# A hybrid decoder layer on eight cores: all projection ahead of the attention, and score pairs handled 1024 columns wide

## The chip, the cores and the metric

One Trainium2 chip, all 8 cores in one launch. Each core takes one half (4096 tokens) of one of the four sequences, with the 2048 tokens before it recomputed as context; there is no exchange between the cores. The metric is the device time in microseconds of the slowest core. Engines: PE is TensorE (its weight loads are the row PEld), DVE is VectorE, ACT is ScalarE, POOL is GpSimd, SP is SyncE, which issues most of the DMAs.

## What is computed

The reference, cut to one layer:

```
a = RMSNorm(x);  [u | q | k | v] = a @ w_in          # D = 1024, four parts of 512
A = per-group linear map of (trailing mean of u over 2/4/8/16 tokens minus u)
B = 8-head attention on RMS-normed q, k with a T5 bias; three (window, dilation)
    patterns (128,1), (512,4), (2048,16), combined by their softmax sums
h = x + concat(A, B) @ w_out
y = h + relu(RMSNorm(h) @ w_up)^2 @ w_down           # D_FF = 4096
```

## The kernel before, in words

A planner (`make_plan`) writes one list of steps, and each engine's program walks through that list and issues its own part of every step, with semaphore waits between engines. So the order of the list is the order of every engine's queue.

**Projection.** A core has 12 blocks of 512 tokens: blocks 0 to 3 are context (k and v, a little u), blocks 4 to 11 are its own. An own block has 16 groups of 8 matmuls 128x512 (`proj_group`, PE L804), each evacuated by DVE (L1111 for q and k, L1103 for v, L1086 for u). A q or k group is squared on ACT (L956), summed over the head by one matmul (L810), turned into a factor by an Ln and an Exp on ACT (L962, L964) and multiplied (DVE L1123 for q, POOL L1245 for k); SP stores it to DRAM (`ksc`, `qsc`, `vsc`). The pooling mixer runs as windows on DVE and POOL (`window_a`, `window_b`, POOL L1263) and four matmuls (L816). Each block also has its token norm: squares of x (ACT L942, or POOL L1238 for late blocks), 8 matmuls (L777).

**Attention.** 16 head halves (`H`; c = 1 for the first 2048 own tokens, c = 2 for the second) of 24 units each give 384 units, taken two at a time (`attention`, 192 pairs). A unit is a 128x512 score tile: 4 matmuls 128x128 (step `S`, PE L842) into bank 2 or 3 of PSUM, an exponential 128x512 (ACT L989) into `PTr`, a product with the exponentiated bias table (DVE L1172) into `PT`, and 4 or 8 matmuls (step `PV`; L871, L880, L883) that accumulate in banks 4 to 7. The PV of a pair stands behind the scores of the next pair. After units 15 and 23 of a head, ACT takes Ln of the sums (L998) and DVE copies the numerators (L1183); for the second head of a pair of heads four Exp (ACT L1003) and four products (POOL L1270) give the output tiles, which SP stores to `mixs`.

K, q and v of a pair of heads come from DRAM (`pair_loads`): K has two buffers, but the v tiles `X1` and `X2` have one, so each part of the next heads' v is loaded when the last PV that reads it is done, and is read again 4 to 10 pairs of units later.

**Fill.** Between the scores of a pair and the PV of the pair before, the planner puts other work for PE. In the kernel before, own blocks 4 to 7 and 6 groups of block 8 are projected first; the other 58 groups of blocks 8 to 11 are the fill of attention steps 0 to 166. From step 194 on the fill is the output projection and MLP (`mlp_item`: L892 for w_out, L905 up, L914 down, each item 8 matmuls 128x512) up to item ("u", 3, 20, 0), which is the cut; what is left runs alone behind the attention. Weight tiles come through a ring of 12 (SP L1395). The fill uses PSUM banks 0 and 1.

**Conversions.** The MLP's weights are first cast to bf16 in DRAM by 18 DMAs that POOL issues (2 for w_out, 8 for w_up, 8 for w_down; L1275 to L1279). In the kernel before all stand between attention steps 2 and 220.

## Time and profile before

| | us |
|---|---|
| three runs | 1718.23, 1720.83, 1910.72 |
| median of the three | 1720.83 |
| span of the profiled execution, slowest core (core 5) | 1718.6 |
| spans of the eight cores | 1697.6 to 1718.6 |
| PE busy in that span | 1569.9 (91%) |

The span runs from the first to the last instruction of the core. The run's own time is not listed beside its profile; the median of the three runs lies 2.2 us above the span, which is taken as what lies around it. A busy time is the sum of an engine's instruction durations; PE's durations overlap where matmuls follow each other, so the start-to-start time is the one to use for its pace.

### The profile page before, as it was taken

The page shows a single profiled execution, that of the slowest core. Times are in us where ns is not written, and L with a number is a line of the kernel's source. Part 1 is how long each engine was busy: PE and PEld are TensorE (multiplying, and loading weights), DVE is VectorE, ACT ScalarE, POOL GpSimd, SP SyncE. Part 2 cuts the span into 40 slices and gives each one's busy share as a digit, 9 for nine tenths or more (in the row PEclk, how much of TensorE's full clock was granted, in tenths as well). Part 3 has the DMA queues.
Part 4 walks back from the last instruction along what each step waited for, and adds up shares of the span by engine and source line. Part 5 has one row for each costly group of instructions (what it writes and reads, how often), then busy time and mean ns, then how long its engine had stood idle before and what let it go on. Part 6 is the DMA issues. An engine that isn't in the chain of part 4 may idle for free.

```text
span 1718.6 us, 31855 instructions; the slowest of 8 cores (1697.6 to 1718.6 us)
## 1 busy us (share of the span) xinstructions
PE 1569.9 (91%) x10256; PEld 803.1 (47%) x10256; DVE 819.1 (48%) x1297; ACT 684.7 (40%) x1181; POOL 223.0 (13%) x194
## 2 busy tenths in 40 slices
PE   3999997877877759999899999999999999999999
PEld 1444444545545534555455555544444444444444
DVE  2477764868767544444434544453332332333320
ACT  2757855655666534334432543341131131221220
POOL 1324453333333100000000000010000000000000
PEclk8989998988999879999999999999999999999999
DMA  8885359896945897767665774556766766666553
GB/s 181 180 182 126 111 133 192 161 170 126 198 133 173 232 120 237 223 188 215 172 221 148 207 231 151 170 178 179 219 189 176 227 178 178 225 174 183 172 160 116
DMA packets 167838, 306.57 MB, mean 178 GB/s; under 512 B 36608, under 2 KB 74624, under 8 KB 164800
## 3 DMA queue, kind: packets, MB, share of 16 engines
q1 hardware_dynamic: 161104, 272.61, 54.0%
q0 software_dynamic: 5280, 31.61, 13.3%
q8 instruction: 91, 1.49, 0.4%
q14 instruction: 67, 0.55, 0.1%
q10 hardware_dynamic: 1296, 0.31, 0.1%
HBM read 290.93 MB, written 64.01 MB: 207 GB/s over the span
## 4 chain that ended last, share of the span: by engine, by line
PE 80%; DMA 6%; issue 3%; ACT 3%; DVE 3%; SPq 2%; POOL 1%; another core or an unknown queue 1%; DVEq 0%; ACTq 0%; POOLq 0%
PE ps L914 26%; PE ps L905 25%; PE ps L804 13%; PE ps L892 6%; PE ps L842 4%; DMA arena<-wup_bf 2%; ACT arena L989 2%; PE ps L777 1%; DMA arena<-xT 1%; PE ps L871 1%; PE ps L883 1%; DMA ksc<-arena 1%; PE ps L880 1%; PE ps L810 1%; SPq L1356 1%
## 5 line engine op out<-in xcount | busy, mean ns | idle before, releaser
L905 PE MATMUL ps<-arena 128*128 128x512 bf16 x2048 | 455.6, 382 | 13.1 <-DMA arena<-wup_bf 13.1
L914 PE MATMUL ps<-arena 128*128 128x512 bf16 x2048 | 459.3, 380 | 0.0
L804 PE MATMUL ps<-arena 128*128 128x512 bf16 (+1 forms) x1280 | 307.1, 390 | 30.3 <-DVE arena L1111 13.9
L905 PEld LDWEIGHTS ps<-arena 128*128 128x128 bf16 x2048 | 199.6, 98 | 248.5 <-issue 20.6
L1204 DVE TENSOR_TENSOR arena<-arena 128x512 bf16<-128x512 f32 x256 | 182.9, 716 | 272.2 <-ACT arena L1023 272.0
L914 PEld LDWEIGHTS ps<-arena 128*128 128x128 bf16 x2048 | 199.4, 98 | 234.2 <-issue 3.1
L1023 ACT ACTIVATE arena<-ps 128x512 f32<-128x512 f32 x256 | 153.0, 598 | 362.4 <-PE ps L905 356.4
L1172 DVE TENSOR_TENSOR arena<-arena 128x512 bf16<-128x512 bf16 x384 | 203.4, 544 | 141.0 <-ACT arena L989 126.8
L989 ACT ACTIVATE arena<-ps 128x512 bf16<-128x512 f32 x384 | 208.0, 594 | 145.9 <-PE ps L842 137.3
L804 PEld LDWEIGHTS ps<-arena 128*128 128x128 bf16 x1280 | 124.8, 101 | 180.9 <-issue 61.6
L842 PE MATMUL ps<-arena 128*128 128x128 bf16 x1536 | 132.1, 229 | 18.6 <-ACT arena L989 10.3
L892 PE MATMUL ps<-arena 128*128 128x512 bf16 x512 | 124.0, 387 | 11.7 <-DMA arena<-mixs 11.6
L1011 ACT ACTIVATE arena<-arena 128x512 f32<-128x512 f32 x64 | 40.4, 631 | 234.1 <-DVE arena L1188 202.2
L1270 POOL TENSOR_TENSOR arena<-arena 128x512 bf16<-128x512 f32 x32 | 44.0, 1383 | 582.2 <-ACT arena L1003 582.0
L1188 DVE TENSOR_TENSOR arena<-ps,arena 128x512 f32<-128x512 f32 x64 | 44.2, 690 | 157.3 <-PE ps L892 157.3
L842 PEld LDWEIGHTS ps<-arena 128*128 128x128 bf16 x1536 | 104.6, 122 | 25.5 <-issue 24.9
L1209 DVE TENSOR_TENSOR arena<-ps,arena 128x512 f32<-128x512 f32 x64 | 44.2, 690 | 146.9 <-PE ps L914 146.9
L1245 POOL TENSOR_TENSOR arena<-arena 128x512 bf16<-128x512 f32 x48 | 66.0, 1381 | 180.8 <-ACT arena L964 155.2
L892 PEld LDWEIGHTS ps<-arena 128*128 128x128 bf16 x512 | 50.2, 99 | 72.4 <-issue 16.9
L1111 DVE TENSOR_TENSOR arena<-ps,arena 128x512 f32<-128x512 f32 x80 | 66.7, 841 | 23.8 <-PE ps L804 23.3
L1263 POOL TENSOR_TENSOR arena<-arena 128x262 f32<-128x262 f32 (+3 forms) x48 | 60.1, 1251 | 132.6 <-DVE arena L1134 128.3
L956 ACT ACTIVATE arena<-arena 128x512 bf16<-128x512 f32 x80 | 49.9, 625 | 46.3 <-DVE arena L1111 46.2
(72 smaller groups left out, 976.1 us busy)
## 6 DMA issues: line engine op xcount, KB each, us to landing
arena<-wup_bf SPq DMA_DIRECT2D x256, 256.0 KB, 3.3
arena<-wdn_bf SPq DMA_DIRECT2D x256, 256.0 KB, 3.3
arena<-wo_bf SPq DMA_DIRECT2D x64, 256.0 KB, 3.2
arena<-xT SPq DMA_DIRECT2D x8, 2048.0 KB, 9.1
out<-arena SPq DMA_DIRECT2D x64, 256.0 KB, 2.4
arena<-vsc SPq DMA_DIRECT2D x72, 192.0 KB, 5.0
arena<-vsc SPq DMA_DIRECT2D x16, 768.0 KB, 7.7
arena<-xT POOLq DMA_DIRECT2D x22, 512.0 KB, 10.4
```

The source lines that it names most:

```text
L804: t = e.matmul(o, lhsT=lhsT, rhs=rhs, start=kt == 0, stop=kt == 7)
L842: t = e.matmul(o, lhsT=lhsT, rhs=rhs, start=True, stop=True)
L892: t = e.matmul(bank(k["bank"]), lhsT=wring[k["wt"] % NW][:, j, :], rhs=mixb[:, j, :], start=j == 0, stop=j == 7)
L905: t = e.matmul(bank(k["bank"]), lhsT=wring[k["wt"] % NW][:, j, :], rhs=cT[:, j, :], start=j == 0, stop=j == 7)
L914: t = e.matmul(bank(k["bank"]), lhsT=wring[k["wt"] % NW][:, j, :], rhs=ffT[:, 8 * q + j, :], start=q + j == 0, stop=q == 3 and j == 7)
L989: e.activation(out=PTr[i % 4], in_=bank(b), func=AF.Exp).then_inc(S["mb%d" % b], 1)
L1023: e.activation(out=rl[k["u"] % 2], in_=bank(k["bank"]), func=AF.Relu).then_inc(S["mb%d" % k["bank"]], 1)
L1111: e.tensor_tensor(out=o, in0=x, in1=y, op=ALU.mult).then_inc(S["mb%d" % bk], 1)
L1172: e.tensor_tensor(out=PT[i % 4].rearrange("p (a b) -> p a b", a=2), in0=PTr[i % 4].rearrange("p (a b) -> p a b", a=2), in1=bass.AP(tab.ten ...
L1204: e.tensor_tensor(out=ffT[:, k["f"], :], in0=r, in1=r, op=ALU.mult).then_inc(S["ff"], 1)
L1245: e.tensor_tensor(out=zs[z % 5].rearrange("p (a r) -> p r a", r=4), in0=r4(raw[z % 4]), in1=r4(rsqk[z % 2]), op=ALU.mult).then_inc(S["z_mu ...
L1263: e.tensor_tensor(out=d, in0=a, in1=c, op=ALU.add).then_inc(S["w_b"], 1)
```

## The change

1. All own blocks (4 to 11) are projected before the attention, all in the same order of groups, with their squares of x on ACT. 
2. For the first 204 units (102 pairs, the first half and 6 pairs of the second) the attention has no fill (`alone` = 204). (A step number in the code is a unit number.) There the scores of a pair go to two neighbouring banks, alternately 2,3 and 0,1; one exponential 128x1024 and one bias product 128x1024 serve both units; and the PV of a pair stands behind the scores of the second pair after it.
3. The products that make the output tiles (step `OY`) move from POOL to DVE.
4. 12 of the 18 conversions are issued during the projection of blocks 4 to 11, the other 6 at attention steps 24 to 144.
5. The residual and the first weights of the MLP are loaded at steps 121 to 167 (before: 162 to 178); the fill with MLP items starts at step 204 (before: 194). The cut is the same.

The diff, cut to its core:

```
-    return b % 2 if b < 8 else 0
+    return b % 2 if b < NBLK - 1 else 0
...
+CONV_AT = {b: (2, 10) if b % 2 else (6,) for b in range(4, NBLK)}
...
+    for at16 in CONV_AT.get(b, ()):
+        put(at16 / 16, lambda: convert(P))
...
-def attention(P, pend, loads, fill, conv_at):
+def attention(P, pend, loads, fill, conv_at, alone):
...
-            bank = 2 + i % 2
-            use = P.bump("mb%d" % bank)
+            two = i < alone
+            bank = (2 + i) % 4 if two else 2 + i % 2
+            use = P.total.get("mb%d" % bank, 0) if two else P.bump("mb%d" % bank)
...
-        for i in ((idx - 2, idx - 1) if idx >= 2 else ()):
+        upto = idx - 2 if idx < alone - 2 else idx
+        for i in range(done, max(done, upto)):
...
-    for b in range(4, 8):
-        for i, t in enumerate(block_thunks(P, pend, b, "act" if b < 7 else "pool")):
+    for b in range(4, NBLK):
+        for i, t in enumerate(block_thunks(P, pend, b, "act")):
             t()
...
-            if b == 7 and i == 14:
+            if b == 8 and i == 5:
                 assert not tab
                 for ld in [x for x in loads if x[0] == 0]:
...
-    proj = [t for b in range(8, 12) for t in block_thunks(P, pend, b, "pool")]
-    for t in proj[:6]:
-        t()
...
-    fill = spread(proj[6:], 0, 166)
-    fill += [(160, kv_end), (161, early), (162, some_weights), (166, some_weights), (170, lambda: load_resid(P, 0)), (174, some_weights), (178, some_weights), (190, joined)] + spread(items[:cut], 194, 386)
-    fill.sort(key=lambda x: x[0])
-    attention(P, pend, loads, fill, tuple(range(2, 122, 10)) + (132, 196, 202, 208, 214, 220))
+    fill = [(1, early), (121, lambda: load_resid(P, 0)), (131, some_weights), (143, some_weights), (155, some_weights), (167, some_weights), (197, joined)]
+    fill += spread(items[:cut], 204, 386)
+    attention(P, pend, loads, fill, (24, 48, 72, 96, 120, 144), 204)
...
-                e.activation(out=PTr[i % 4], in_=bank(b), func=AF.Exp).then_inc(S["mb%d" % b], 1)
...
+                if k["two"]:
+                    e.activation(out=PTr2[i // 2 % 2], in_=ps[:, (b - 1) * 512:(b + 1) * 512], func=AF.Exp).then_inc(S["wx"], 1)
...
+                    ew.wait_ge(S["wx"], i // 2 + 1)
+                    if i >= 4:
+                        ew.wait_ge(S["pv"], i - 3)
+                    e.tensor_tensor(out=PT2[i // 2 % 2].rearrange("p (a b) -> p a b", a=4),
+                                    in0=PTr2[i // 2 % 2].rearrange("p (a b) -> p a b", a=4),
+                                    in1=bass.AP(tab.tensor, tab.offset, [list(tab.ap[0]), [0, 4], [1, 256]]),
+                                    op=ALU.mult).then_inc(S["p_mul"], 1)
```

A score, an exponential or any other writer of banks 0 to 3 that comes behind a wide pair waits for the wide exponential's semaphore `wx` as well.

PE in the first half of the attention, the kernel before (L842 scores, L871, L880 and L883 the PV of three patterns, L804 a projection group, L810 a head sum):

```order
L804 MATMUL ps<-arena 128x512 x8
L880 MATMUL ps<-arena 128x2x32 x16
L842 MATMUL ps<-arena 128x128 x8
L804 MATMUL ps<-arena 128x512 x8
L883 MATMUL ps<-arena 128x128 x8
L842 MATMUL ps<-arena 128x128 x8
L810 MATMUL ps<-arena,bones 128x512
L880 MATMUL ps<-arena 128x2x32 x16
L842 MATMUL ps<-arena 128x128 x8
L804 MATMUL ps<-arena 128x512 x8
L883 MATMUL ps<-arena 128x128 x8
```

The same place in the changed kernel, where L855 is the scores, and L884, L893 and L896 are the PV:

```order
L855 MATMUL ps<-arena 128x128 x8
L893 MATMUL ps<-arena 128x2x32 x16
L855 MATMUL ps<-arena 128x128 x8
L896 MATMUL ps<-arena 128x128 x8
L855 MATMUL ps<-arena 128x128 x8
L893 MATMUL ps<-arena 128x2x32 x16
L855 MATMUL ps<-arena 128x128 x8
L896 MATMUL ps<-arena 128x128 x8
L855 MATMUL ps<-arena 128x128 x8
```

The projection groups and head sums no longer stand between the units; between two score groups there is only the PV of the pair two before.

ACT at the end of a head in the first half, before (L989 the exponential of one unit, L956, L962, L964 and L968 of the projection, L998 the Ln of the sums, L1003 the Exp of an output tile):

```order
L989 ACTIVATE arena<-ps 128x512 x2
L956 ACTIVATE arena<-arena 128x512
L989 ACTIVATE arena<-ps 128x512 x2
L968 ACTIVATE arena<-ps,small 128x512 x2
L998 ACTIVATE arena<-ps 64x4x128 x2
L989 ACTIVATE arena<-ps 128x512 x2
L962 ACTIVATE arena<-ps,small 128x512
L964 ACTIVATE arena<-arena 128x512
L956 ACTIVATE arena<-arena 128x512
L1003 ACTIVATE arena<-arena 128x512
L989 ACTIVATE arena<-ps 128x512 x2
L1003 ACTIVATE arena<-arena 128x512
L989 ACTIVATE arena<-ps 128x512 x2
```

In the changed kernel, over nearly a whole pair of heads (L1011 the wide exponential, L1022 the Ln, L1027 the Exp of an output tile):

```order
L1011 ACTIVATE arena<-ps 128x1024 x6
L1022 ACTIVATE arena<-ps 64x4x128 x2
L1011 ACTIVATE arena<-ps 128x1024 x4
L1022 ACTIVATE arena<-ps 64x4x128 x2
L1011 ACTIVATE arena<-ps 128x1024 x8
L1022 ACTIVATE arena<-ps 64x4x128 x2
L1011 ACTIVATE arena<-ps 128x1024
L1027 ACTIVATE arena<-arena 128x512
L1011 ACTIVATE arena<-ps 128x1024
L1027 ACTIVATE arena<-arena 128x512
```

ACT has only the exponentials and the endings of the heads left there, one exponential for two units.

POOL's queue from the middle of the attention's first half, before (L1270 output products, L1245 k products, L1279 conversions of w_down, L1263 windows):

```order
L1270 TENSOR_TENSOR arena<-arena 128x16x4x8 x2
L1245 TENSOR_TENSOR arena<-arena 128x4x128
L1263 TENSOR_TENSOR arena<-arena 128x2x131 x2
L1263 TENSOR_TENSOR arena<-arena 128x2x2x131 x2
L1263 TENSOR_TENSOR arena<-arena 128x8x130
L1263 TENSOR_TENSOR arena<-arena 128x4x128
L1270 TENSOR_TENSOR arena<-arena 128x16x4x8 x4
L1279 DMA wdn_bf<-w_down 32x16384 x5
L1270 TENSOR_TENSOR arena<-arena 128x16x4x8 x16
```

The end of POOL's queue in the changed kernel (L1306 windows, L1288 k products, L1314 conversions of w_down):

```order
L1306 TENSOR_TENSOR arena<-arena 128x2x131 x2
L1306 TENSOR_TENSOR arena<-arena 128x2x2x131
L1314 DMA wdn_bf<-w_down 32x16384
L1306 TENSOR_TENSOR arena<-arena 128x2x2x131
L1306 TENSOR_TENSOR arena<-arena 128x8x130
L1306 TENSOR_TENSOR arena<-arena 128x4x128
L1288 TENSOR_TENSOR arena<-arena 128x4x128 x4
L1314 DMA wdn_bf<-w_down 32x16384 x6
```

The last six conversions stand directly behind block 11's last k products, with no other POOL instruction and no wait between them.

## Rows read from the trace of the kernel before

**Rows 1.** Windows: stretch, length, busy us (x instructions) of each engine, clock, DMA share, GB/s
```profile
203.20:235.70 32.50, 32.29 (x150) 14.58 (x149) 20.98 (x24) 23.61 (x39) 20.30 (x15) 1.00 0.43 110
...
260.00:565.00 305.00, 237.53 (x2479) 151.46 (x2479) 211.94 (x326) 183.82 (x333) 95.20 (x78) 0.90 0.77 168
565.00:650.00 85.00, 55.78 (x462) 32.40 (x459) 39.48 (x69) 32.67 (x60) 7.72 (x9) 0.79 0.91 171
650.00:1137.00 487.00, 474.73 (x3634) 257.63 (x3632) 227.09 (x397) 195.41 (x348) 18.72 (x14) 0.99 0.65 194
1137.00:1719.00 582.00, 577.45 (x2682) 261.77 (x2680) 189.25 (x277) 112.34 (x186) 3.02 (x2) 1.00 0.62 183
```

**Rows 2.** Timeline of PE, 236 to 262 us: start, length, instructions, idle before
```profile
235.74 1.89 PE L777 MATMUL ps<-arena,onesm 128*128 128x512 bf16 x8
...
237.69 10.52 PE L804 MATMUL ps<-arena 128*128 128x512 bf16 x48
...
260.58 1.01 PE L842 MATMUL ps<-arena 128*128 128x128 bf16 x8 [6.11 <-DMA arena<-qsc]
```

**Rows 3.** Windows of the scores alone (L842): PE, PEld, clock, DMA share, GB/s
```profile
244.00:565.00 321.00, 66.02 (x736) 51.68 (x736) 0.90 0.77 168
```

**Rows 4.** Windows of the projection groups alone (L804), same columns
```profile
244.00:565.00 321.00, 130.94 (x508) 49.63 (x506) 0.90 0.77 168
```

**Rows 5.** Timeline of all engines, 505 to 520 us
```profile
506.66 1.09 ACT L989 ACTIVATE arena<-ps 128x512 bf16<-128x512 f32 x2
...
517.27 0.61 PE L883 MATMUL ps<-arena 128*128 128x128 bf16 x8
...
517.71 0.61 PE L842 MATMUL ps<-arena 128*128 128x128 bf16 x8
...
517.98 1.07 ACT L998 ACTIVATE arena<-ps 64x512 f32<-64x512 f32 x2 [1.25 <-PE ps L883]
```

**Rows 6.** Groups of instructions by shape, 640 to 850 us (POOL nearly idle)
```profile
L989 ACT ACTIVATE arena<-ps 128x512 bf16<-128x512 f32 x72 | 39.0, 594 | 27.5 <-PE ps L842 25.8
...
L1172 DVE TENSOR_TENSOR arena<-arena 128x512 bf16<-128x512 bf16 x72 | 30.3, 424 | 27.7 <-ACT arena L989 24.4
...
L1003 ACT ACTIVATE arena<-arena 128x512 f32<-128x512 f32 x6 | 3.8, 632 | 0.0
```

**Rows 7.** The same groups, 290 to 560 us (POOL busy)
```profile
L1172 DVE TENSOR_TENSOR arena<-arena 128x512 bf16<-128x512 bf16 x160 | 105.6, 684 | 37.4 <-ACT arena L989 33.7 <-issue 0.8 <-PE ps L883 0.7
...
L962 ACT ACTIVATE arena<-ps,small 128x512 f32<-128x512 f32 x25 | 17.4, 697 | 3.2 <-POOL arena L1245 3.1
```

**Rows 8.** DMA, 244 to 565 us: queues (packets, MB, share of 16 engines), issues, landing
```profile
q1 hardware_dynamic: 28098, 37.73, 41.9%
q0 software_dynamic: 1200, 15.73, 35.0%
...
arena<-vsc SPq DMA_DIRECT2D x39, 192.0 KB, 5.9
```

**Rows 9.** DMA queues and issues, 565 to 650 us
```profile
q0 software_dynamic: 240, 5.24, 53.3%
...
wdn_bf<-w_down POOLq DMA_DIRECT2D x5, 1024.0 KB, 34.1
```

**Rows 10.** Timeline of PE, 543 to 660 us
```profile
582.50 7.33 PE L892 MATMUL ps<-arena 128*128 128x512 bf16 x24 [6.28 <-DMA arena<-mixs]
...
606.60 1.06 PE L871 MATMUL ps<-arena 128*128 128x64 bf16 x16
607.47 1.04 PE L842 MATMUL ps<-arena 128*128 128x128 bf16 x8
...
647.31 5.62 PE L905 MATMUL ps<-arena 128*128 128x512 bf16 x16 [9.62 <-DMA arena<-wup_bf]
```

**Rows 11.** Window in the mixed stage, columns as in rows 1
```profile
525.00:530.00 5.00, 3.25 (x40) 2.25 (x40) 3.65 (x6) 2.26 (x4) 0.65 (x1) 1.00 0.23 79
```

**Rows 12.** Timeline of PE at the end of the attention
```profile
1140.17 2.10 PE L905 MATMUL ps<-arena 128*128 128x512 bf16 x9
```

77 lines of the change are left out of this document (52 added, 25 removed).

## The prediction

> **What bounds the kernel now.** I read the windows by stage first. One own block of projection, blocks 6 to 7, takes 32.5 us with PE busy 32.29 and the clock at 1.00 [rows 1]: PE sets that stage. From 650 us to the end PE is busy 474.73 of 487 and 577.45 of 582 us: PE sets those too, and nothing in them can shrink but work. What is loose lies between: from 260 to 565 us, attention with projection as fill, PE is busy 237.53 of 305 us at a mean clock of 0.90, and from 565 to 650 us, the start of the MLP, 55.78 of 85 us at 0.79 [rows 1]. No engine is full there, DMA is at 0.77 and 0.91. So the chain score, exponential, product, PV and the DMAs set these two stages. The PE timeline then shows the waits one by one: 6.11 us for the first q, and in the MLP's start 6.28 us for the mixed input and 9.62 us for an up weight [rows 2, 10].
>
> A full clock pair of units costs PE little: a PV group starts 0.44 us before the score group behind it (517.27 to 517.71), and a score group has the same 8 matmuls [rows 5]; I take 0.46 + 0.45 = 0.91 us. At the lower level (1.2 GHz) the PV takes 0.87 (606.60 to 607.47) [rows 10], so a pair costs about 1.72.
>
> **The change, stage by stage.** I put the changed kernel on the time axis of the profiled execution (span 1718.6).
>
> *Start of block 8.* The row at 237.69 is 48 matmuls, the last three groups of block 7 and the first three of block 8, each 1.73 us: block 8 begins at 242.9 [rows 2]. Up to there the order of block 7's groups changes and its squares go from POOL to ACT. ACT is busy 23.61 of 32.5 us [rows 1], so four squares of 1 us fit. Cost 0.
>
> *Projection of blocks 8 to 11 alone.* Three blocks at 32.3 and a last one without the norm of a next block (8 matmuls, 1.7): 3 x 32.3 + 30.5 = 127.4. The attention begins at 370. The conversions that now lie here: 15.73 MB of the software queue take 35.0% of 321 us, 7.1 us per MB [rows 8], and 1.5 conversions of 1 MB per block add 10.7 us of DMA, 0.33 of a block. With the 0.43 of rows 1 that is 0.76: they fit, at no cost to PE. If not, x arrives late and PE pays some us per block; I keep up to 8 in the range. The first loads of k, q and v stand in block 8, over 100 us early, so the 6.11 us wait goes.
>
> *Attention without fill, 102 pairs.* Candidates for its pace:
> - PE: 102 x 0.91 = 93 us.
> - DVE: POOL idle, a 512 product takes 424 ns, POOL busy 684 [rows 6, 7]. 1024 wide is not in the trace; from no extra time to twice the quiet one it lies between 424 and 848 ns, and POOL beside it would make up to 1.37. POOL is idle in this stage, so I take 0.7, nearer the quiet double. Copies and output products add an estimated 0.3 per pair: 1.0 us, 102 us.
> - ACT: two exponentials back to back take 1.09 us [rows 5], one alone 0.594 [rows 6]. One of 1024 must lie between 0.59 and 1.19; the 1.09 hold two fixed parts, so I take 1.0. A head has 4 Ln at 0.54 [rows 5]: 34 up to unit 204, 18 us. 16 Exp of 632 ns [rows 6] are 10. Block 11's tail (4 pool outputs, 3 head factors, 10 activations of 0.69 [rows 7]) is 7. Sum 102 + 18 + 10 + 7 = 137 us.
> ACT is the highest. Does the chain let it run? With two pairs in flight a score group waits for the exponential two before: 0.45 + 0.2 to drain + 1.0, about 1.8 us in two periods of 1.3. A PV stands two score groups behind its own, 2.6 us, and needs 0.2 + 1.0 + 0.7 and three semaphores, about 2.2. Yes, so 137.
>
> *DMA in that stage.* It becomes the near rival. Six conversions are issued at once (POOL's rows end in x6 with no wait), and five took 53.3% of 85 us, 45 us, each landing after 34.1 (median) [rows 9]: six are 54. Four pairs of heads load 4.96 MB each (K 1.05, q 0.52, v 3.39 by the sizes in the code); with output tiles, 12 weights and a residual that is 27 MB, at 3.57 us per MB (41.9% of 321 us for 37.73 MB) [rows 8] 96 us. Sum 150 us of all sixteen engines in a stage of about 137 to 160. A part of v is freed at PV 20 of a head and read at unit 4 of the next, 4 pairs or 5.2 us later; such a load lands after 5.9 us under load [rows 8]. So I charge 16 us of waits (four pairs of heads, more for the first, beside the conversions) and 3 for a slow clock behind them. From 0 to 50 is possible. Stage: 137 + 19 = 156; unit 204 is reached at 526.
>
> *MLP with attention.* Left from there to the attention's end are 244 items and 90 pairs: 244 x 1.727 + 90 x 0.91 + 1 = 504 us. Before, unit 204's scores start at 607.47 [rows 10] with 8 items done, and the attention ends at 1140.17 [rows 12]: 532.7 us for 236 items and 90 pairs, 490. That is 43 us of waits and slow clock. Between 565 and 650 PE is idle 29.2 us [rows 1]; with the 6.28 and smaller waits ahead of unit 204 taken off I put 17 behind it (9.62 of it in one wait [rows 10]) and 5 for the slow matmuls that follow each: 22, while five conversions and a 2 MB load were in the DMA queues. These 22 go, since no conversion is left and the weights are loaded by unit 167. The 20 later ones stay. New here is the start that lay before 607 until now: the wait for the mixed input (6.28, [rows 10]) with 3 of slow clock, some 3 for the norm, and a few us as the ring fills: 16. So 504 + 20 + 16 = 540; end at 1066.
>
> *Tail.* Unchanged, 1718.6 - 1140.2 = 578.4 us. Span 1644.4, and 2.2 for what lies around it: 1647 us, 4.3% below the median of 1720.8. Checked the other way: the attention stage gives about 52 and the MLP's start 22.
>
> **A rule that speaks against the change.** The trace shows the clock at 1.00 in a stretch where PE is busy only 3.25 of 5 us [rows 11], and a slow group behind the pauses of 6.28 and 9.62 us (24 matmuls in 7.33 us, 16 in 5.62, where the quiet pace is 0.216 each) [rows 10]. The Trainium skill, "TensorE: Matmul & The Clock Gate", section "A second HAM failure mode: psum-queue depth-cycling", says that cycling through PSUM banks with small idle gaps between matmul groups can make the clock go back and forth. This stage would do just that, with PE busy about 0.7. By that rule the forecast falls to rival 2; the row speaks for the full clock.
>
> **Rivals.**
> 1. *DMA becomes the bound of the new stage.* 150 us of work at the share of 0.77 that the mixed stage reached [rows 1] takes 195 us instead of 156: 39 more, 1686. For it: the sum above, and single buffers for v. Against: much of it (conversions) is not waited for. 16%.
> 2. *The clock stays low or pairs don't overlap.* At 1.2 GHz PE needs 102 x 1.72 = 175, with tail and waits 201: 45 more, 1692. Without a clock change the pace of before bounds it: 321 us minus 130.9 of projection groups [rows 4] for 736 / 8 = 92 pairs [rows 3] is 2.07 us per pair, 211 us, 1702. Against: low clock keeps PE full, which has raised it each time. 12%.
> 3. *Slower.* Every reload of v comes late. If the conversions and the 5 MB of each pair of heads make three waits of 11 us each in all four pairs of heads (the part freed at PV 20, the long pattern, the last groups), that is 132 instead of 16: 1763. DVE adds to it, since an output product that waits for a store now stands in front of the bias products. It decides from 74 us above my stage (230 us), 18 more per pair of heads; from there the kernel is slower than before. For it: a median landing of 34.1 us where the queues were full [rows 9], against 5.9 [rows 8]. Against: only the first two pairs of heads meet the conversions. 6%.
> 4. *Better.* No wait in the stage and a smooth start: 1647 - 19 - 10 = 1618. 11%.
>
> **How the numbers follow.** The forecast has 55%; its own range is 1630 to 1672. The range for 8 in 10 goes from 1616 (rival 4) to 1705 (rivals 1 and 2). A difference of 2% is about what a measurement of this kernel tells from none, here below 1686.4. Under it lie the forecast, rival 4 and half of rival 1 with a part of 2: 0.77. Within 2%: the rest of 1 and 2: 0.17. Slower: rival 3, 0.06.
>
> **What would show it.** Block spacing 32 us up to block 11 and scores from 370; the wide exponential near 1.0 us and ACT over 85% busy between 370 and 526 with the clock at 1.00; DVE's wide product near 0.7; waits on v under 5 us each; unit 204 at 526; no weight wait of 9 us after it; then 540 and 578. It is wrong if the stage takes over 190 us, if conversions stretch the blocks, or if the MLP's start still loses 40 us.

## The result, and the profile after

| | before | after |
|---|---|---|
| median | 1720.9 us (13 runs) | 1728.4 us (13 runs) |
| ratio after / before | | 1.004, 95% interval 1.0026 to 1.0053 |
| span of the profiled execution, slowest core | 1718.6 us | 1726.8 us |

The forecast was 1647 us. The changed kernel is 0.4% slower than before, so some 82 us of span are missing. (In some executions the cores of one die have a lower granted clock and take longer, up to 1938 us here; the ratios leave those out.)

The windows of the changed kernel, cut at its own stages, with the columns of [rows 1]:

```profile
175.00:262.00 87.00, 87.00 (x399) 39.16 (x398) 58.62 (x80) 66.53 (x105) 41.45 (x39) 0.99 0.88 146
262.00:325.00 63.00, 44.27 (x180) 18.60 (x178) 29.61 (x40) 27.53 (x42) 15.59 (x15) 0.81 0.98 208
325.00:400.00 75.00, 75.00 (x350) 33.96 (x348) 55.23 (x74) 47.59 (x75) 33.30 (x28) 1.00 0.64 118
403.00:600.00 197.00, 120.46 (x2131) 109.74 (x2132) 107.04 (x149) 130.53 (x158) 6.88 (x9) 0.84 0.78 173
600.00:650.00 50.00, 30.89 (x258) 19.14 (x255) 23.10 (x41) 16.03 (x28) 0.00 (x0) 0.73 0.36 98
650.00:1138.00 488.00, 478.07 (x3596) 258.09 (x3595) 238.41 (x409) 193.56 (x346) 0.00 (x0) 0.99 0.64 193
1138.00:1727.00 589.00, 584.63 (x2741) 265.79 (x2739) 193.17 (x284) 115.82 (x192) 0.00 (x0) 1.00 0.62 183
```

What to see: from 175 to 262 us the projection runs at full PE (87.00 of 87 us, over two and a half blocks). Then come 63 us in which PE is busy only 44.27 while the DMA share is 0.98, and the attention stage, 120.46 of 197 us at a clock of 0.84. Behind 650 us PE is as full as in [rows 1]. The PE timeline puts times on it (start, length, instructions, idle time before and who ended it):

```profile
244.39 1.89 PE L784 MATMUL ps<-arena,onesm 128*128 128x512 bf16 x8
...
280.69 0.59 PE L827 MATMUL ps<-arena,poolw 128*128 128x512 bf16 x1 [10.24 <-DVE arena L1168]
...
318.80 0.58 PE L819 MATMUL ps<-arena,bones 128*128 128x512 bf16 x1 [8.49 <-ACT arena L973]
...
403.53 0.88 PE L855 MATMUL ps<-arena 128*128 128x128 bf16 x8 [0.79 <-DVE arena L1135]
...
480.79 1.19 PE L893 MATMUL ps<-arena 128*128 128x64 bf16 x16 [20.92 <-DMA arena<-vsc]
...
614.46 5.85 PE L907 MATMUL ps<-arena 128*128 128x512 bf16 x19 [11.16 <-DMA arena<-mixs]
...
1147.91 0.61 PE L896 MATMUL ps<-arena 128*128 128x128 bf16 x8
```

L784 is the norm sum of block 8; [rows 2] have it at 235.74. L855 are the scores, L893 the PV of the middle pattern, L907 the output projection, whose first group opens the MLP. The scores start at 403.53, the score of unit 204 stands at 600.0, and the last PV of the attention ends at 1148. The stage from the first score to the point where PE stops before the first L907 group (614.46 - 11.16) is 199.8 us long; it is the measure of all runs below and is called the stage there. All these times are those of core 4, the slowest. Over the eight cores the first score comes at 397.4 to 405.1 us (median 400.6), and the stage is 189.5 to 200.8 us long (median 198.0).

Where the 82 us are, against the forecast:

| piece | forecast | measured | missing |
|---|---|---|---|
| norm sum of block 8 | 235.7 | 244.4 | 8.7 |
| from there to the first score | 134.3 | 159.1 | 24.8 |
| first score to unit 204 | 156 | 196.5 | 40.5 |
| unit 204 to the end of the attention | 540 | 548 | 8 |
| tail | 578.4 | 578.4 | 0 |

(The forecast's 134.3 is 370 less the 235.7 at which [rows 2] have the norm sum.)

**The projection.** What stops PE at 280.69 is seen in the other engines, 262 to 282 us:

```profile
262.46 0.32 SPq L1341 DMA_DIRECT2D qsc<-arena  x1
...
278.12 0.75 DVE L1147 SCALAR_TENSOR_TENSOR arena<-arena,small 128x512 bf16<-128x512 f32 x1 [11.91 <-DMA ksc<-arena]
...
280.33 0.32 SPq L1362 DMA_DIRECT2D arena<-ksc  x1
```

A q product (DVE L1147) writes one of five staging tiles and must wait until the store of five tiles ago (`ksc`) has landed: 11.91 us. PE waits behind DVE. SP issues nothing between 262.46 and 280.33: the first load of K stands in its queue with a wait for all stores of the blocks before, and the last of these, a `qsc` store, was issued just ahead. The chain of waits has this landing as one piece, and 20 us later another one, behind the first loads that SP issues from 280 to 295 us:

```profile
262.46 17.74 DMA qsc<-arena
...
300.71 14.90 DMA qsc<-arena
```

Two such waits are seen on two of the eight cores only (4 and 5). The other six have none at 280 us and a single one of 19 to 23 us at 313 to 321 us: the same loss, in one piece.

The same staging wait, 10.58 us on DVE, stands behind the 9.87 us of PE at 171.55. Around it one cast of w_out is under way, and `ksc` stores take 24.1 us to land (before, in the same stretch and without a cast, 5.7):

```profile
q0 software_dynamic: 336, 2.10, 59.6%
q1 hardware_dynamic: 1906, 2.38, 34.5%
...
ksc<-arena SPq DMA_DIRECT2D x2, 128.0 KB, 24.1
```

**The attention stage.** The two new instructions are as forecast, and so is the engine order. Groups of instructions by shape, 500 to 550 us, a stretch with few waits:

```profile
L1011 ACT ACTIVATE arena<-ps 128x1024 bf16<-128x1024 f32 x36 | 36.0, 1023 | 5.8 <-PE ps L855 5.1 <-issue 0.2
L1199 DVE TENSOR_TENSOR arena<-arena 128x1024 bf16<-128x1024 bf16 x36 | 25.0, 697 | 14.1 <-ACT arena L1011 8.4 <-PE ps L884 3.0 <-PE ps L896 1.4
L855 PE MATMUL ps<-arena 128*128 128x128 bf16 x288 | 22.9, 222 | 3.9 <-ACT arena L1011 3.9
...
L1225 DVE TENSOR_TENSOR arena<-arena 128x512 bf16<-128x512 f32 x5 | 6.5, 1304 | 0.0
```

The exponential 128x1024 takes 1.02 us (the forecast had 1.0), the product 0.70 (0.7). What the stage waits for are loads (the DMA view, 413 to 470 us; columns of [rows 9]):

```profile
q0 software_dynamic: 258, 5.83, 93.9%
q1 hardware_dynamic: 299, 0.42, 3.9%
...
wdn_bf<-w_down POOLq DMA_DIRECT2D x6, 1024.0 KB, 39.3
arena<-vsc SPq DMA_DIRECT2D x2, 768.0 KB, 33.3
arena<-vsc SPq DMA_DIRECT2D x3, 192.0 KB, 35.0
```

POOL issued six casts at 412.76 in one go. For 57 us the software queue holds 93.9% of the sixteen engines, and everything that SP issues gets 3.9%: 0.42 MB. Loads of v take 33 to 40 us to land (5.9 in [rows 8]), and PE waits 20.92 us at 480.79 for one of them.

### The profile page after: what moved, and what is told of

It reads as the page before. It is cut to its first block, busy times and chain, and to the rows that moved or that the text cites. A ratio compares the mean times of both kernels' runs of the same rounds, so it can differ in the third digit from the quotient of the medians.

```text
span 1726.8 us, 31025 instructions; the slowest of 8 cores (1705.2 to 1726.8 us)
## 1 busy us (share of the span) xinstructions
PE 1557.4 (90%) x10256; PEld 804.9 (47%) x10256; DVE 798.3 (46%) x1227; ACT 694.7 (40%) x1095; POOL 148.2 (9%) x146
## 4 chain that ended last, share of the span: by engine, by line
PE 78%; DMA 9%; issue 3%; ACT 3%; DVE 3%; SPq 3%; DVEq 0%; POOL 0%; ACTq 0%; POOLq 0%
PE ps L931 25%; PE ps L922 24%; PE ps L811 12%; PE ps L907 7%; PE ps L855 4%; DMA qsc<-arena 2%; DMA ksc<-arena 2%; PE ps L884 1%; PE ps L893 1%; DMA arena<-vsc 1%; PE ps L896 1%; DMA mixs<-arena 1%; DMA arena<-mixs 1%; DMA arena<-w_in 1%; ACT arena L1011 1%
## 5 line engine op out<-in xcount | busy, mean ns | idle before, releaser
L931 PEld LDWEIGHTS ps<-arena 128*128 128x128 bf16 x2048 | 199.1, 98 | 233.4 <-issue 0.9
L811 PE MATMUL ps<-arena 128*128 128x512 bf16 (+1 forms) x1280 | 295.9, 383 | 3.1 <-DVE arena L1083 3.1
L1247 DVE TENSOR_TENSOR arena<-arena 128x512 bf16<-128x512 f32 x256 | 177.0, 693 | 246.2 <-ACT arena L1047 246.2
L855 PE MATMUL ps<-arena 128*128 128x128 bf16 x1536 | 132.1, 233 | 15.3 <-ACT arena L1011 7.4
L907 PE MATMUL ps<-arena 128*128 128x512 bf16 x512 | 123.3, 386 | 18.4 <-DMA arena<-mixs 16.1
L1013 ACT ACTIVATE arena<-ps 128x512 bf16<-128x512 f32 x180 | 97.4, 592 | 77.9 <-PE ps L855 73.8
L1011 ACT ACTIVATE arena<-ps 128x1024 bf16<-128x1024 f32 x102 | 102.1, 1023 | 63.9 <-PE ps L855 58.3
L1207 DVE TENSOR_TENSOR arena<-arena 128x512 bf16<-128x512 bf16 x180 | 75.0, 424 | 87.6 <-ACT arena L1013 77.9
L855 PEld LDWEIGHTS ps<-arena 128*128 128x128 bf16 x1536 | 106.1, 123 | 19.1 <-issue 18.9
L1199 DVE TENSOR_TENSOR arena<-arena 128x1024 bf16<-128x1024 bf16 x102 | 71.1, 701 | 88.2 <-PE ps L893 39.2
L893 PE MATMUL ps<-arena 128*128 128x64 bf16 x1024 | 45.7, 200 | 54.0 <-DMA arena<-vsc 35.3
L907 PEld LDWEIGHTS ps<-arena 128*128 128x128 bf16 x512 | 49.8, 99 | 78.6 <-issue 23.7
L1288 POOL TENSOR_TENSOR arena<-arena 128x512 bf16<-128x512 f32 x48 | 65.7, 1373 | 122.3 <-ACT arena L981 102.8
```

The source lines that it names most:

```text
L811: t = e.matmul(o, lhsT=lhsT, rhs=rhs, start=kt == 0, stop=kt == 7)
L855: t = e.matmul(o, lhsT=lhsT, rhs=rhs, start=True, stop=True)
L907: t = e.matmul(bank(k["bank"]), lhsT=wring[k["wt"] % NW][:, j, :], rhs=mixb[:, j, :], start=j == 0, stop=j == 7)
L931: t = e.matmul(bank(k["bank"]), lhsT=wring[k["wt"] % NW][:, j, :], rhs=ffT[:, 8 * q + j, :], start=q + j == 0, stop=q == 3 and j == 7)
L1011: e.activation(out=PTr2[i // 2 % 2], in_=ps[:, (b - 1) * 512:(b + 1) * 512], func=AF.Exp).then_inc(S["wx"], 1)
L1013: e.activation(out=PTr[i % 4], in_=bank(b), func=AF.Exp).then_inc(S["mb%d" % b], 1)
```

## Experiments

Three questions: is it the casts at all; is it when and where they are issued, or how they are packed; and what of it is due to the wide form. The theories that met: the time of the sixteen DMA engines is what is short, and casts take it wherever they stand (theory B in what follows); only the burst of six casts issued at once does the harm; a queue of large packets holds back the loads (theory H). All ratios are to the kernel before, on the same chip.

| label | ratio (95%) | median us | first score | stage | first score, 8 cores | stage, 8 cores |
|---|---|---|---|---|---|---|
| the change | 1.004 (1.0026-1.0053) | 1728.4 | 403.5 | 199.8 | 400.6 | 198.0 |
| e1_no_conv | 0.9748 (0.9701-0.9796) | 1675.9 | 389.7 | 164.4 | 385.9 | 154.7 |
| e1b_before_no_conv | 0.9853 (0.9829-0.9878) | 1688.8 | 254.8 | | 254.2 | |
| e2_paced | 1.0028 (1.0004-1.0053) | 1725.8 | 398.6 | 194.7 | 398.0 | 191.3 |
| e3_store_waits | 1.0048 (1.0031-1.0065) | 1725.1 | 397.1 | 202.3 | 397.2 | 200.4 |
| e4_paced_spread | 0.9977 (0.993-1.0025) | 1721.2 | 384.4 | 187.4 | 377.6 | 188.1 |
| e5_narrow | 1.0071 (1.0046-1.0095) | 1727.7 | 403.2 | 197.5 | 399.9 | 198.1 |
| e6_pieces_8k | none | 1809.0 | 457.7 | 211.0 | 453.4 | 211.1 |
| e7_pieces_2k | 1.0003 (0.9984-1.0022) | 1717.3 | 401.4 | 193.9 | 396.7 | 187.4 |
| e18_pieces_all_engines | 1.0028 (1.0016-1.004) | 1719.9 | 399.7 | 199.1 | 399.7 | 192.2 |
| e11_conv_late | 0.9973 (0.9958-0.9987) | 1714.1 | 402.0 | 161.6 | 399.0 | 158.9 |
| e10_conv_moved | 0.9926 (0.9895-0.9956) | 1705.2 | 401.5 | 162.0 | 392.1 | 158.6 |
| e12_conv_moved_narrow | 0.9953 (0.9931-0.9976) | 1711.2 | 386.3 | 171.5 | 391.4 | 161.7 |
| e13_before_paced | 0.9931 (0.9906-0.9955) | 1706.6 | 256.4 | | 254.4 | |
| e14_no_conv_spread | 0.9705 (0.9682-0.9729) | 1665.1 | 375.3 | 165.5 | 375.8 | 159.2 |
| e15_conv_early_mlp | 0.987 (0.9835-0.9904) | 1698.5 | 391.0 | 161.8 | 386.3 | 160.2 |
| e17_small_packets | 0.9914 (0.989-0.9938) | 1702.6 | 389.9 | 161.8 | 387.6 | 157.2 |
| e19_best_pieces_all | 0.9856 (0.9835-0.9877) | | 388.1 | 158.9 | 381.4 | 155.6 |

Medians are over all runs of a kernel and the chips differ, so the ratio is what is compared. The ratio of e19 rests on two runs, 1688.6 and 1690.5 us, and its median is left out; e6 has no ratio, its runs lie from 1788 to 1994 us. First score and stage are those of the slowest core of the one profiled execution; the last two columns have the median of its eight cores, which moves less. Cores of one execution lie up to 23 us apart in the first score and up to 17 us in the stage, so a difference of less than some 10 us between two slowest cores says little. The profiled execution of e4 (1700.8 us) is the fastest of its ten, that of e13 (1699.7) of its seven.

**Without the casts (e1_no_conv, e1b_before_no_conv).** The up and down tiles are read from the cast w_out blocks, and 16 of the 18 casts are left out, in the changed kernel and in the kernel before. What the MLP computes is then not the reference's; the reads stay the same in number and size, but no longer wait for a cast. So these two runs price the casts together with those waits:

```
-                    src = wup_bf[m // 4].rearrange
+                    src = wo_bf[m // 4 % 2].rearrange
...
-                elif i < 10:
-                    e.dma_start(out=wup_bf[i - 2], in_=w_up[i - 2]).then_inc(S["conv_u"], 16)
-                else:
-                    e.dma_start(out=wdn_bf[i - 10], in_=w_down[i - 10]).then_inc(...)
```

> The changed kernel with 16 of its 18 conversions left out (only w_out is cast; the up and down tiles are read from the two cast blocks of w_out, so the reads stay the same in number and size, and the MLP's values are not the reference's). Theory A (what was lost is waiting behind bursts in the DMA queues: the conversions and the first 7 MB of attention loads): the blocks run 32 us apart to the end, the attention begins near 375 instead of 403, the wait of 20.9 us and the four of 4 to 7 us in 420 to 480 go, the stage takes about 150, time 1635 to 1655. Rival B (sheer DMA work, wherever it stands): also faster, but V loads still late in every pair of heads, 1665 to 1690. Rival C (the pairs' own chain sets a pace near 1.9 us): stage stays over 185, 1690 or more.

> The kernel before with the same 16 conversions left out and the same reads in place of the up and down tiles. It prices them in the old order. If the conversions cost both kernels alike (about 50 us, as in the changed one without them), this is near 1668; if the old order hid them better, because they stood apart from each other and beside slower attention, it is 1680 to 1700, and then the changed order without conversions is the faster of the two.

Measured: the casts cost the changed kernel 0.0292 of the ratio, 50 us, and the kernel before 0.0147, 25 us. The 1676 us fall in the range of e1's rival B, with loads of v still late (waits of 3.5 to 7.4 us), and not in that of theory A. Without them the changed order is 1.1% faster than the order before (0.9748 / 0.9853), so the change does give something. The forecast's 156 us run to unit 204, which stands 3.3 us ahead of the end of the stage (600.0 and 603.3 in the change), so they are 159 by this measure, and 164.4 is near them (154.7 in the median of the cores). In the projection a wait of 10.5 us at 306, behind the burst of first loads, stays.

**The burst (e2_paced).** Each cast waits for the PV count of its place, so POOL issues the six one by one:

```
+                if k["pv"]:
+                    ew.wait_ge(S["pv"], k["pv"])
```

> The changed kernel with each of the last six conversions held back on POOL until the PV that the planner had placed ahead of it is done (units 24, 48, ... 144), nothing else. Theory A (burst): the 41 us of waits between 420 and 488 shrink to about 12, some waits of 2 to 4 us appear later: 1695 to 1705. Rival B (sheer DMA work of the stage): the waits are only spread, 1715 to 1727. Rival D (conversions held back reach into the MLP's start): over 1727.

```profile
450.61 1.01 PE L893 MATMUL ps<-arena 128*128 128x64 bf16 x16 [10.72 <-DMA arena<-vsc]
...
495.94 1.01 PE L893 MATMUL ps<-arena 128*128 128x64 bf16 x16 [10.14 <-DMA arena<-vsc]
...
555.02 1.01 PE L893 MATMUL ps<-arena 128*128 128x64 bf16 x16 [13.84 <-DMA arena<-vsc]
```

The stage gains 5 us (7 in the median of the cores), and the ratio moves by no more than its interval. In place of the single wait of 20.92 us stand these three and one of 6.3 us with no DMA named. The theory that the burst of casts does the harm falls: spread out, six casts take nearly as much.

**The stores and first loads (e3_store_waits, e4_paced_spread).** In e3 the loads for the first heads wait for the stores counted at the start of block 8 and not for those just issued:

```
+            if b == 8 and i == 0:
+                first_total = dict(P.total)
...
-                    emit_load(P, ld[1], ld[2])
+                    emit_load(P, ld[1], ld[2], first_total)
```

> The changed kernel, but the first loads of k, q and v wait only for the stores issued by the end of block 7 (all that they read), not for those of block 8 issued just ahead of them. Theory A: SP no longer stands 17.7 us at the first k load with the stores of block 8 queued behind it, so the 10.2 us idle of PE at 270 to 280 and the slow clock behind it go, while the 8.5 us at 310 stay because 7 MB of loads still stand ahead of the stores: about 1714. Rival B: DMA is full anyway, the store lands as late and PE waits the same: 1724 to 1729.

Core 5, the slowest here, has no wait at 280 and one of 16.20 us at 313.53. That alone shows little, since six cores of the change look like this too; over the cores the wait there is 16 to 19 us, where it was 19 to 23, and the whole is not faster (1714 us had been expected, 1725 came). Leaving out the wait for the newest stores gives back a few us at most: the burst of loads is still there. In e4 the loads are also issued one at a time, one every five groups of the projection, together with the pacing of e2:

```
-            if b == 8 and i == 5:
+            if b >= 8 and (b * 16 + i - 133) % 5 == 0 and b * 16 + i >= 133:
...
-                for ld in [x for x in loads if x[0] == 0]:
+                for ld in [x for x in loads if x[0] == 0][:1]:
```

> The changed kernel with the last six conversions held back to their units, the first loads waiting only for stores up to block 7, and those first loads spread one by one over blocks 8 to 11 instead of 7 MB at once; the conversions' packets stay at 22 KB. Theory A (bursts): the projection's waits of 10.2 and 8.5 us go, first score near 380, time 1695 to 1705. Theory H: the first part goes too (no burst of loads), but the attention keeps its waits of 10 us behind each conversion: first score near 382, stage 195, time 1705 to 1715.

Its window over the stretch that lost most:

```profile
262.00:325.00 63.00, 62.37 (x289) 27.88 (x288) 41.77 (x60) 43.79 (x67) 27.36 (x25) 1.00 0.99 183
```

PE is busy 62.37 of 63 us (62.1 to 63.0 on all eight cores, 39.7 to 44.3 in the change), though the DMA share is 0.99: it was not the full engines that stopped PE here but the burst, ahead of stores and x. One wait of 4.37 us is left at 346.71, beside the one near 170, and the first score comes at 384.4, 19 us earlier (23 in the median of the cores). e15 below has the same projection and gains less: 14 us in the median, with waits of up to 12 us left on some cores. So the repairs win back 14 to 23 us of the projection, and the stage keeps 187 us: the casts are still in it. The ratio of 0.9977 can't be told from the kernel before, and the median of 1721 us lies outside both ranges that had been expected. But eight of its ten runs fall into two lots, four from 1701 to 1707 and four from 1721 to 1725 us, and the profiled one is of the first. What sets them apart stays open, so the 19 us are shown for the first lot only.

**The wide form (e5_narrow, e12_conv_moved_narrow).** Two exponentials and two products of 512 in place of one of 1024, with the pairs, banks and waits as they are (the exponentials are shown, the product is split in the same way):

```
-                    e.activation(out=PTr2[i // 2 % 2], in_=ps[:, (b - 1) * 512:(b + 1) * 512], func=AF.Exp).then_inc(S["wx"], 1)
+                    e.activation(out=PTr[i % 4 - 1], in_=bank(b - 1), func=AF.Exp)
+                    e.activation(out=PTr[i % 4], in_=bank(b), func=AF.Exp).then_inc(S["wx"], 1)
```

> The changed kernel with two exponentials of 512 and two products of 512 in place of the wide ones, same waits, same order. If width matters in this stage: ACT 1.09 instead of 1.02 and DVE 0.75 to 0.85 instead of 0.70 per pair over 102 pairs, up to 8 us in stretches without a DMA wait: 1729 to 1736. If the stage is bound by DMA waits throughout: no change, within 3 us of the changed kernel.

```profile
L1201 DVE TENSOR_TENSOR arena<-arena 128x512 bf16<-128x512 bf16 x69 | 26.3, 424 | 11.2 <-ACT arena L1012 8.1 <-PE ps L884 2.5 <-PE ps L893 0.3
...
L1011 ACT ACTIVATE arena<-ps 128x512 bf16<-128x512 f32 x35 | 21.0, 601 | 4.7 <-PE ps L855 4.2
L1012 ACT ACTIVATE arena<-ps 128x512 bf16<-128x512 f32 x35 | 21.0, 601 | 0.0
```

Two narrow exponentials take 1.20 us against 1.02, two products 0.85 against 0.70. Yet the stage is 197.5 us, no longer than with the wide form (198.1 against 198.0 in the median of the cores), since DMA sets its end: a saving of 0.18 us x 102 = 18 us on the busiest engine bought nothing there that can be seen. The ratio is 0.0031 higher, with intervals that overlap. For a stage without casts, e12 is e10 (below) with the same edit:

> The same with two exponentials and two products of 512 in place of the wide ones. With the DMA waits gone ACT is the pace of the stage: 0.07 us more per pair over 102 pairs and a little more on DVE, so 5 to 9 us slower than the kernel with moved conversions. If the pairs' pace there is set by PE and the semaphores: within 3 us.

171.5 against 162.0 us on the slowest cores, but 161.7 against 158.6 in the median of the cores: the wide form is worth about 3 us of the stage, and most of the 9.5 is which core happened to be the slowest. The ratios differ by 0.0027, and their intervals overlap. So a small gain of the wide form is likely, but not shown.

**The packets (e6_pieces_8k, e7_pieces_2k, e18_pieces_all_engines).** The view of 413 to 470 us shows 5.83 MB in 258 records on the software queue and 0.42 MB in 299 on the hardware queue, nearly as many of each, though 14 times the bytes. The Trainium skill, "DMA: Bandwidth & Descriptors", section "Queues, rings and completion order", says that each DMA engine takes turns between its queues a whole packet at a time. The rows of this stretch agree with it: nearly equal numbers of records, of very unequal size. If that were the cause (theory H), smaller packets would help. The casts are cut, first into two column halves per row:

```
+                def cut(t):
+                    return t.rearrange("p (c e) -> c p e", e=2048)
...
-                    e.dma_start(out=wdn_bf[i - 10], in_=w_down[i - 10])
+                    e.dma_start(out=cut(wdn_bf[i - 10]), in_=cut(w_down[i - 10]))
```

> The changed kernel, each conversion cut into pieces of 2048 elements (8 KB read, 4 KB written) by its access pattern; places and bytes as they were. From 413 to 470 in the changed kernel the software queue moved 258 packets with 5.83 MB and the hardware queue 299 packets with 0.42 MB. Theory H (the engines take one packet of each queue in turn, so packets of 22 KB leave the 384-byte to 6 KB packets of the v loads almost nothing): v loads land in under 15 us, the 20.9 us wait falls under 8, the stage from first score to unit 204 falls from 200 to 165 to 178, time 1690 to 1708. Theory B (sheer DMA work): the stage stays at 190 to 200, 1720 to 1730.

The kernel needs 1809 us, the worst of all: the six casts of the burst land after 83.9 us (median, issued from 466 us on) where they took 39.3. The two issued ahead of them, at 431 and 448 us, land after 52.0 us (12.6 in the change for the two at the same place). With two pieces outermost the queue held a share of only 24.3% from 413 to 470 us and was slow all the same, as if few engines worked at each cast. Both theories' ranges are missed. With eight pieces of 512 elements (e = 512):

> The same with pieces of 512 elements (2 KB read, 1 KB written). Theory H: v loads land earlier still, the conversions later; stage 160 to 175, 1685 to 1705, unless the conversions, now slow, reach into the MLP's start. Theory B: as the changed kernel or a little slower, since small packets move fewer bytes per us: 1722 to 1740.

Its 1717 us again lie between the two ranges. It is a little faster than the change, 1.0003 against 1.004 with intervals that don't touch, and the stage is 187.4 us in the median of the cores against 198.0; the v loads of 192 KB land after 16.3 us. So smaller pieces help, but by 6 us of 1728.

Eight outer pieces might still limit the engines, so e18 has the same 512 elements under an outermost dimension of 64, `"(a b) (c e) -> b c a e"` with a = 2:

> The changed kernel with all 18 conversions cut into pieces of 512 elements (2 KB read, 1 KB written), as in the run with 2k pieces, but with an outermost dimension of 64 instead of 8, so that the cut does not limit how many DMA engines share a conversion. Theory H (a queue of large packets holds the loads back, packet by packet): the share of the hardware queue between 413 and 470 us rises above the 20.2% of the first cut, conversions land no later than in the changed kernel, the first stage from the first score to the first w_out group takes 180 us or less, ratio to the kernel before 0.985 to 0.995. Theory B (the time of the sixteen DMA engines is short, whatever the packets): v tiles land sooner, but the sum of work is the same, the stage stays between 188 and 200 us and the ratio at 0.996 to 1.006.

Its DMA view, 413 to 470 us:

```profile
q0 software_dynamic: 4484, 4.53, 76.9%
q1 hardware_dynamic: 2438, 3.18, 24.5%
...
wdn_bf<-w_down POOLq DMA_DIRECT2D x3, 1024.0 KB, 73.5
arena<-vsc SPq DMA_DIRECT2D x9, 192.0 KB, 19.4
```

The part on packets came true: SP's transfers now move 3.18 MB in the time in which they moved 0.42, and loads of v land after 19.4 us, not 33 to 40. But the casts are slower: the x3 are the last three of the burst, and all six (408 to 470 us) land after 57.3 us in the median instead of 39.3. The sixteen engines are as full as before, the stage is 199.1 us (192.2 in the median of the cores) and the ratio 1.0028, no clear gain. Theory H falls as the main cause of the lost time; 6 to 11 us of the stage, and in e7 0.4% of the ratio, may be left to it. Turns between queues say who waits, and the sum of work says how long.

**The six late casts moved (e11_conv_late, e10_conv_moved).** The six are issued behind unit 202, paced:

```
-    attention(P, pend, loads, fill, (24, 48, 72, 96, 120, 144), 204)
+    attention(P, pend, loads, fill, (202, 210, 218, 226, 232, 238), 204)
```

> The changed kernel with its last six conversions moved out of the attention without fill, to units 202, 210, 218, 226, 232 and 238, each held back on POOL until the PV planned ahead of it is done; nothing else. Theory B (the stage of units 0 to 204 is short of DMA: 150 us of transfers in a stage that the engines could do in 145): with 50 us of transfers less it falls from 200 to 162 to 170 us as in the run without conversions, and the second half, at a DMA share of 0.65, takes them for 0 to 12 us: 1690 to 1705. Rival E (conversions cost the same wherever they stand, since their packets hold every other queue up): the MLP part grows by 30 us, 1718 to 1730.

```profile
579.01 8.24 PE L907 MATMUL ps<-arena 128*128 128x512 bf16 x24 [15.42 <-DMA arena<-mixs]
...
703.67 3.57 PE L907 MATMUL ps<-arena 128*128 128x512 bf16 x8 [18.23 <-DMA arena<-mixs]
```

The stage falls to 161.6 us, 38 less than in the change (39 in the median of the cores): 6.4 us per cast. But from unit 204 to the end of the attention it takes 574 us instead of 548: the next output projection waits 18.23 us for its input, where in the change it waits for none so long. 26 of the 38 us come back, and the 1714 us lie between what theory B and rival E had said. e10 adds the repairs of e3 and e4 and issues the first twelve casts two per block in blocks 6 to 11:

```
-CONV_AT = {b: (2, 10) if b % 2 else (6,) for b in range(4, NBLK)}
+CONV_AT = {b: (4, 12) for b in range(6, NBLK)}
```

> As the last, and the projection mended too: first loads wait for block 7's stores only and are spread over blocks 8 to 11; the other twelve conversions stand two to a block in blocks 6 to 11 (none in blocks 4 and 5, where the bias table is loaded). Theory B: no wait over 5 us in the projection, first score 372 to 382, stage 162 to 170, 1660 to 1680, faster than both kernels by over 2%. Rival E: conversions in the projection cost what they did, first score 390 or later, 1690 to 1715.

0.9926, 0.7% faster than the kernel before and 1.1% faster than the change; the 1660 to 1680 us that had been expected are far off. Two casts per block leave waits of 3.01, 6.87, 6.56, 1.99 and 4.19 us in the projection, and the second output projection again waits, 16.08 us. (The first score is at 401.5 here and at 386.3 in e12, whose projection is the same. The medians of the cores are 392.1 and 391.4: it is the cores that lie so far apart, not the executions.)

**Is it the order of before that was mistuned? (e13_before_paced.)** The kernel before with its last five casts paced by the PV count:

> The kernel before with its last five conversions held back to units 196 to 220 (they went out together at 595). Theory B: the 9.6 and 3.5 us waits for up weights at 630 to 647 go and the slow clock behind them, nothing else moves: 1700 to 1708. Rival E: they are waited for elsewhere, 1714 to 1720.

0.9931, with no 9.6 us wait for an up weight (the largest left there is the 6.95 us for the mixed input). So the kernel before had an easy 0.7% in that burst, and it lay in the 22 us that the prediction took for the change's own gain. It is the fairer mark for the versions below: against it the change is 1.1% slower (1.004 / 0.9931).

**What the order is worth without casts (e14_no_conv_spread).** e1 with the repairs of e3 and e4; the same casts are left out:

> The changed kernel without 16 conversions (as in the first experiment, same reads, values of the MLP not the reference's) and with the first loads waiting for block 7's stores only and spread over blocks 8 to 11. Theory F (the projection's excess over 370 is the conversions and the burst of first loads, nothing else): first score 368 to 378, stage 160, MLP as before, total 1650 to 1660. Rival G (even then something else in the projection stalls): first score 385 or later.

```profile
208.00:370.00 162.00, 162.00 (x752) 73.28 (x751) 118.39 (x157) 109.59 (x169) 69.80 (x58) 1.00 0.48 132
375.00:535.00 160.00, 116.58 (x2115) 105.94 (x2115) 103.95 (x146) 128.05 (x156) 4.04 (x3) 0.90 0.56 160
```

PE is busy 162.00 of 162 us where the change had two waits, and the first score comes at 375.3 (373.6 to 377.0 on all eight cores). A wait of 10.20 us at 168.68 is still in that, beside a w_out cast, which this kernel makes. So the forecast's 370 was right but for DMA. The stage is 165.5 (159.2 in the median of the cores) with ACT busy 128 of 160, 80% where the forecast looked for over 85%. Against e1b the order, with its loads spread, is 1.5% faster (0.9705 / 0.9853).

**The best version (e15_conv_early_mlp).** Twelve casts where the change has them, the other six paced between units 206 and 226, with the repairs of e3 and e4:

```
-    attention(P, pend, loads, fill, (24, 48, 72, 96, 120, 144), 204)
+    attention(P, pend, loads, fill, (206, 210, 214, 218, 222, 226), 204)
```

> All 18 conversions in place: twelve in the projection where the change has them, the last six held back to units 206 to 226, ahead of the load of the second mixed input (which stands at unit 236), first loads waiting for block 7's stores and spread. Theory: the waits of 16 to 26 us for the second mixed input at 694 to 705 came from conversions issued just ahead of it and go; first score near 384, stage 160, then 545 to the attention's end: 1665 to 1685, faster than both kernels. Rival E: the wait only moves to the up or down weights, 1695 to 1710.

```profile
646.76 3.57 PE L925 MATMUL ps<-arena 128*128 128x512 bf16 x8 [18.09 <-DMA arena<-wup_bf]
```

0.987: 1.3% faster than before, 1.7% faster than the change and 0.6% faster than the kernel before with its casts paced (e13), and it leaves nothing of the work out. The 1665 to 1685 us of the theory are missed; rival E had 1695 to 1710. The casts have again left a mark, 18.09 us of wait for an up weight, and unit 204 to the end is 569 us. The cut casts of e7 and of e18 in this version:

> The last kernel (conversions early in the MLP part, all 18 in place) with the conversions cut into pieces of 512 elements. Theory H (an engine takes one packet of each queue in turn, so big conversion packets hold the weight tiles of 2 KB rows up): the 18.1 us wait for an up weight at 647 falls below 6 and the other waits don't grow: 1680 to 1692. Theory B (what is short is the engines' time): the wait is only moved or cut in pieces, 1693 to 1705, as the last kernel.

> The version with twelve early conversions and six paced behind unit 206, whose stores and first loads are spread, with the same cut of all conversions. Before: ratio 0.987 uncut, 0.991 with the cut of outermost dimension 8. Theory H: the 18 us wait for an up weight goes and no later wait for the second mix takes its place, ratio 0.975 to 0.983. Theory B: the waits behind unit 204 move from one tile to another and their sum stays, ratio 0.985 to 0.992.

In e17 the wait for the up weight falls to 2.10 and 3.58 us, and the next output projection waits 19.71: about the same time at another tile, ratio 0.9914. In e19 it is 7.27 and 5.49 us, and the ratio of 0.9856 lies within the interval of the uncut version. Between theory B and H it is B here too, though e19's ratio is at the edge of what B expected.

Two parts of the change have no run of their own: the output products on DVE, and the PV that stands two pairs behind its scores. What each of them gives or costs is not shown.

## Why the prediction was wrong

The forecast was 4.3% faster, 1647 us with a range up to 1705; measured was 0.4% slower, 1728 us. Two of its steps failed: the projection of blocks 8 to 11 "at no cost to PE", and the "16 us of waits" in the stage without fill. By its own steps:

- *Start of block 8, cost 0.* Wrong by 8.7 us. The step weighed ACT's squares, which do fit, and not the cast that now stands in block 5: with it stores land after 24.1 us, DVE waits 10.58 us for a staging tile, PE 9.87. e10 and e12, whose casts begin in block 6, show that it is the casts in blocks 4 and 5: on none of their sixteen cores is there a wait near 170, and stores land after 5.6 us in the same stretch (e10, 145 to 172 us).

```profile
ksc<-arena SPq DMA_DIRECT2D x2, 128.0 KB, 5.6
```

- *Projection of blocks 8 to 11 alone: "With the 0.43 of rows 1 that is 0.76: they fit, at no cost to PE".* This is one of the two steps that failed, 24.8 us against 8 kept. The mean was near (0.76, against 0.79 measured from 262 to 400 us), but a mean doesn't tell whether it fits. It leaves out that the first loads, those of the first pair of heads and the K of the second, fall into the same blocks as one burst of 6 MB, and that the stores of the projection share the engines with them and have only five staging tiles. From 262 to 325 us the share is 0.98. In the median of the cores the first score comes at 400.6 in the change, at 377.6 in e4 and 386.3 in e15 (spread, no wait on new stores), at 385.9 in e1 (no casts, the burst kept) and at 375.8 in e14 (both). So burst and casts both count, and either repair alone gives back more than half.
- *Pace of the attention without fill.* PE, DVE and ACT were sized right: exponential 1.02 against 1.0, product 0.70 against 0.7, ACT busy 130.5 against 137 us, and ACT is the busiest engine. The stage without casts in it is 159 to 166 us (e1, e10, e11, e14, e15, e17, e19), against 159 by the forecast. That it comes so near is in part luck: the forecast's 19 us for waits and clock were meant to cover the casts too, and the loads of v alone use them up (waits of 3 to 8 us, clock 0.90 to 0.93).
- *"So I charge 16 us of waits ... and 3 for a slow clock".* The other step that failed: moving the six casts away takes 38 us off the stage. The 54 us of DMA work for six casts was about right: 5.83 MB of their 6.29 took 93.9% of 57 us. The mistake was to count them as work that is not waited for. A DMA engine that works on a cast does not work on the v that is needed next, with single buffers 4 pairs ahead. e11 shows the price, 38 us for six casts. It is rival 1: its 195 us are near the measured 196.5, and what its 1686 us lack are the projection's 33 us and the 8 behind unit 204. Its argument against itself, that much of the work is not waited for, is what failed.
- *MLP with attention, 540.* 548, and no wait for a weight is left, as said; the first wait is 11.16 us where 6.28 was forecast.
- *Tail, 578.4.* The same.
- *Rival 2, the clock.* From 500 to 550 us PE is busy 37.64 of 50 us and the clock is 1.00 [rows 11 had 3.25 of 5]. Over the stage it is 0.84: it is low in the first 10 us (0.66) and around the long waits (0.50 from 473 to 483 us, beside the one of 20.92), and it rises to 0.93 in the stage of e11 and e15, where those waits are gone. The rule of the Trainium skill, "TensorE: Matmul & The Clock Gate", section "A second HAM failure mode: psum-queue depth-cycling", was not seen to act between 500 and 550 us.
- *Rival 3.* Its mechanism is there in the first two pairs of heads (the 20.92 us, and waits of 7.35, 5.15 and 3.95 us with no DMA named) and not in the later ones, whose waits for v are 2.4 to 6.5 us. The stage stayed 34 us under its 230; the kernel is slower by the projection's waits together with rival 1.

What was not asked at all is what the casts cost in the kernel before. There they lay beside stages in which PE, DVE and POOL had other work, and cost 25 us; the change put them into two stages that wait for DMA, where they cost 50.

With that the sum closes, on the slowest cores. Of the 82 us, e14 (no casts, loads spread) gets back 59: its span is 1667.5 against the forecast's 1644.4. Of the 23 that stay, 5 are the first score (375.3 against 370), 6 or 7 the stage (165.5 against 159), and the rest lies behind it. And of the 74 us by which the forecast was to be faster (1718.6 - 1644.4), 23 are these, and 25 the kernel before gains as well when its casts are left out (e1b). 26 stay, which is the 1.5% between e14 and e1b: all that the new order is worth by itself, its first loads spread. The change lost this and 7 us more: 25 of these 33 are what the casts cost it beyond what they cost the kernel before (50 - 25), and some 7 the first loads that were not spread (0.9748 against 0.9705). Each of these has an uncertainty of several us. Open is which part of the 50 us lies in the six late casts and which in the ten early ones, since removal of the six alone was not run: moved, they give back 26 of 38 us elsewhere.

## What to carry to other kernels

A transfer that nothing waits for is not free where others are waited for: price it by the time that it takes from all DMA engines, in the stage in which it lies, and look at that stage's loads and stores, not at a mean share. Before one core of one execution is read as the effect of an edit, look at the same stretch on the others. Before fill is taken out of a stage, list what the longer stage was hiding: here 54 us of casts. When stores wait behind loads, look at how many staging tiles there are, and at every wait that a burst of loads holds at the head of SP's queue.
